# Two-block model kernel: mLSTM convolutions before the HGRN statistics, folded squares, input in four parts

### Which function is being tuned?

```python
def rms_norm(x, g):
    xf = x.astype(jnp.float32)
    y = xf * lax.rsqrt(jnp.mean(xf * xf, axis=-1, keepdims=True) + EPS)
    return (y * g.astype(jnp.float32)).astype(x.dtype)

# first block
h = rms_norm(x, mix_norm)
(u_a, q_b, f_b, i_b, og_b, cx_c, v_c, o_c, ig_c, fg_c, gates) = split(h @ w_in)
y_a = s5_mixer(u_a, ...)
y_b = hgrn2_mixer(q_b, f_b, i_b, og_b, ...)     # ends with rms_norm per head, times silu(og_b)
y_c = mlstm_mixer(cx_c, v_c, o_c, ig_c, fg_c, ...)  # begins with silu(causal_dwconv(cx_c)), 4 taps, 768 channels
merged = sum of sigmoid(g) * (y @ w_branch part)
x = x + merged @ w_out
x = x + conv_ffn(rms_norm(x, ffn_norm))
x = rms_norm(x, final_norm)
# second block: norm and in-projection, pooling and attention, out-projection,
# norm and PEER experts, norm and a gate on a per-layer embedding
```

### Which lines change?

The convolutions of the mLSTM stand before the wait for the HGRN's sums on VectorE, and ScalarE splits more panels ahead of and between the functions that follow. For the norms 1, 2, 3, 6 and 7, GpSimd or VectorE adds the four quarters of the squares into the first (three additions of 128x1024), and TensorE sums 4 tiles instead of 16; for 1, 6 and 7 that sum now stands in the middle of the second panel, and one more panel is split before the square root. x arrives in four DMAs, each with its own semaphore.

```diff
+FOLD = {2: 3, 1: 0, 6: 6, 3: 0, 7: 3}
...
+        def fold(eng, r, sq, q, ready=True):
+            if ready:
+                eng.wait_ge(rms_sq, 4 * r + q + 1)
+            done = folded_dve if eng is nc.vector else folded_pool
+            c, first = slice(4 * q * T, 4 * (q + 1) * T), sq[:, 0:4 * T]
+            eng.tensor_tensor(first, first, sq[:, c], ALU.add).then_inc(done, 1)
+            eng.wait_ge(done, FOLD[r] + q)
...
-            sp.dma_start(res[:], xT).then_inc(x_in, 16)
+            for q in range(4):
+                c = slice(4 * q * T, 4 * (q + 1) * T)
+                sp.dma_start(res[:, c], xT[:, c]).then_inc(x_in[q], 16)
...
+            def folded_sums(r, sq, bank=4):
+                pe.wait_ge(folded_dve if r in (3, 7) else folded_pool, FOLD[r] + 3)
+                for k in range(4):
+                    mm = pe.matmul(ps[:, bank, 0:T], ones, sq[:, k * T:(k + 1) * T], start=(k == 0), stop=(k == 3))
+                mm.then_inc(rms_ss, 1)
...
             def split_residual(n, p, name, r, sq):
-                for j in range(6):
+                for j in range(4):
                     project_split(n + j, p + j, name if j == 0 else None, x=x)
-                square_quarter(r, sq, KD, 0)
-                with pe.Fori(0, 2) as i:
-                    for j in range(6, 10):
+                with pe.Fori(0, 3) as i:
+                    for j in range(4, 8):
                         project_split(n + j, p + j, None, i, x=x)
-                    square_quarter(r, sq, KD, 1, i=i)
-                for j in range(14, KD):
-                    project_split(n + j, p + j, None, x=x)
...
-            split_loop(PANELS["up"], OUT["up"], 2 * FT, tiles="ffn", middle=lambda: square_quarter(1, nx(), KD, 3))
+            project_split(PANELS["up"], OUT["up"], None, tiles="ffn")
+            project_split(PANELS["up"] + 1, OUT["up"] + 1, None, middle=lambda: folded_sums(1, nx()))
+            split_loop(PANELS["up"] + 2, OUT["up"] + 2, 2 * FT - 2)
...
             project_split(PANELS["in2"] + 1, OUT["in2"] + 1, None)
-            sum_squares(2, sq_final, KD)
-            sum_squares(3, nx(), KD, 5)
+            folded_sums(2, sq_final)
+            folded_sums(3, nx(), 5)
...
-            split_loop(PANELS["pq"], OUT["pq"], KD, tiles="ffn2", middle=lambda: square_quarter(6, sq_attn, KD, 3))
+            project_split(PANELS["pq"], OUT["pq"], None, tiles="ffn2")
+            project_split(PANELS["pq"] + 1, OUT["pq"] + 1, None, middle=lambda: folded_sums(6, sq_attn))
+            split_loop(PANELS["pq"] + 2, OUT["pq"] + 2, KD - 2)
...
-            sum_squares(7, nx(), KD)
-            split_loop(PANELS["pg"] + 1, OUT["pg"] + 1, KD - 1)
+            project_split(PANELS["pg"] + 1, OUT["pg"] + 1, None, middle=lambda: folded_sums(7, nx()))
+            split_loop(PANELS["pg"] + 2, OUT["pg"] + 2, KD - 2)
...
# VectorE
-            dve.wait_ge(S["hg_ss"], 1)
-            ... (hg_ms, reciprocal, six products, yb_done: moved behind the loop below)
             for k in range(6):
                 x, w = zt(ZC + k), mca[:, k * T:(k + 1) * T]
                 dve.wait_ge(evac_done, ZC + k + 1)
                 L(ts(w, x, pc("conv_w", 18 + k), pc("conv_b", k), ALU.mult, ALU.add))
                 for d in range(1, 4):
                     last = stt(w[:, d:T], x[:, 0:T - d], pc("conv_w", (3 - d) * 6 + k), w[:, d:T], ALU.mult, ALU.add)
...
+            dve.wait_ge(S["hg_ss"], 1)
+            ... (the same statements)
...
             rests(dve, PANELS["in2"] + 1)
+            for q in range(1, 4):
+                fold(dve, 3, nx(), q)
...
             rests(dve, PANELS["pg"])
-            statistics(7, meanwhile=lambda: rests(dve, PANELS["pg"] + 1))
+            for q in range(1, 4):
+                fold(dve, 7, nx(), q)
+            rests(dve, PANELS["pg"] + 1)
+            statistics(7, meanwhile=lambda: rests(dve, PANELS["pg"] + 2))
...
# ScalarE
-            act.wait_ge(x_in, 16)
-            squares(res, hn1, KD)
+            squares(res, hn1, KD, lambda q: act.wait_ge(x_in[q], 16))
...
             read_ahead(ml_panel(j), ZC + j, 3)
+            read_ahead(ml_panel(j + 3), ZC + j + 3, 1)
             act.wait_ge(S["hg_ms"], 1)
             tell("hg_rt", fn(heq[:, 0:HG * T], heq[:, 0:HG * T], ACT.Sqrt))
-            read_ahead(ml_panel(j + 3), ZC + j + 3, 5)
+            read_ahead(ml_panel(j + 4), ZC + j + 4, 2)
             act.wait_ge(S["ml_conv"], 1)
             tell("ml_ca", fn(mca, mca, ACT.Silu))
+            read_ahead(ml_panel(j + 6), ZC + j + 6, ML_ALL - j - 6)
...
             tell("ml_ln", fn(r1, r1, ACT.Ln))
-            read_ahead(ml_panel(j + 8), ZC + j + 8, ML_ALL - j - 8)
...
# GpSimd
-            rests_loop(pool, PANELS["wout"] + 1, KD)
+            for q, (a, b) in enumerate(((1, 10), (10, 14), (14, KD + 1))):
+                for j in range(a, b):
+                    rests(pool, PANELS["wout"] + j)
+                fold(pool, 1, nx(), q + 1)
...
+            for q in range(1, 4):
+                fold(pool, 2, sq_final, q)
             rests_loop(pool, PANELS["in2"] + 1, 16)
...
-            rests_loop(pool, PANELS["wout2"] + HALF + 1, HALF)
+            for q, (a, b) in enumerate(((1, 5), (5, 7), (7, HALF + 1))):
+                for j in range(a, b):
+                    rests(pool, PANELS["wout2"] + HALF + j)
+                fold(pool, 6, sq_attn, q + 1)
```

More of the change, by code:

```diff
@@ L384, in two_blocks_kernel @@
         gx = [area3(4096 + (4 + k) * T, T) for k in range(2)]
-        x_in, par_in, con_in, mix_in, pos_in, p_in, out_st = (sem(s) for s in (
-            "x_in", "par_in", "con_in", "mix_in", "pos_in", "p_in", "out_st"))
+        par_in, con_in, mix_in, pos_in, p_in, out_st = (sem(s) for s in ("par_in", "con_in", "mix_in", "pos_in", "p_in", "out_st"))
+        x_in = [sem(f"x_in{q}") for q in range(4)]
+        folded_pool, folded_dve = sem("folded_pool"), sem("folded_dve")
         landed = [sem(f"landed{s}") for s in range(4 * SLOTS)]
@@ L1138, in _ @@
                     half_panel(j, g)
-                if j % 2 and j > HALF + 1:
-                    square_quarter(6, sq_attn, KD, (j - HALF) // 2 - 1)
-            split_loop(PANELS["pq"], OUT["pq"], KD, tiles="ffn2", middle=lambda: square_quarter(6, sq_attn, KD, 3))
+            project_split(PANELS["pq"], OUT["pq"], None, tiles="ffn2")
+            project_split(PANELS["pq"] + 1, OUT["pq"] + 1, None, middle=lambda: folded_sums(6, sq_attn))
+            split_loop(PANELS["pq"] + 2, OUT["pq"] + 2, KD - 2)
             n = PANELS["subk"]
@@ L1268, in _ @@
             dve.wait_ge(par_in, 16)
-            dve.wait_ge(x_in, 16)
+            for q in range(4):
+                dve.wait_ge(x_in[q], 16)
             s = [s5s[:, 16 * k:16 * k + 16] for k in range(16)]
@@ L1409, in _ @@
                 tell("hg_oc", dve.tensor_copy(yt(4 + h), ps[:, 5, 0:T]))
-            dve.wait_ge(S["hg_ss"], 1)
-            r6 = heq[:, 0:HG * T]
-            tell("hg_ms", ts(r6.rearrange("p (a t) -> p a t", t=BANK), ps[:, 4:7, :], 1.0 / P, EPS, ALU.mult, ALU.add))
-            dve.wait_ge(S["hg_rt"], 1)
-            L(dve.reciprocal(r6, r6))
-            for h in range(HG):
-                L(stt(yt(4 + h), yt(4 + h), pc("hg_norm", h), r6[:, h * T:(h + 1) * T], ALU.mult, ALU.mult))
-            tell("yb_done", tt(yt(4, 6), yt(4, 6), zt(ZG, 6), ALU.mult))
             for k in range(6):
@@ L1429, in _ @@
                         L(last)
+            dve.wait_ge(S["hg_ss"], 1)
+            r6 = heq[:, 0:HG * T]
+            tell("hg_ms", ts(r6.rearrange("p (a t) -> p a t", t=BANK), ps[:, 4:7, :], 1.0 / P, EPS, ALU.mult, ALU.add))
+            dve.wait_ge(S["hg_rt"], 1)
+            L(dve.reciprocal(r6, r6))
+            for h in range(HG):
+                L(stt(yt(4 + h), yt(4 + h), pc("hg_norm", h), r6[:, h * T:(h + 1) * T], ALU.mult, ALU.mult))
+            tell("yb_done", tt(yt(4, 6), yt(4, 6), zt(ZG, 6), ALU.mult))
             dve.wait_ge(evac_done, ZIF + 1)
@@ L1530, in _ @@
             add_residual(OUT["wout"], KD, "ffn")
-            statistics(1, meanwhile=lambda: rests(dve, PANELS["up"] + 1))
+            rests(dve, PANELS["up"] + 1)
+            statistics(1, meanwhile=lambda: rests(dve, PANELS["up"] + 2))
             N["ff_out"], N["ff_conv"] = Count(dve, S["ff_out"]), Count(dve, S["ff_conv"])
@@ L1539, in ffn_pair @@
                     p = OUT["up"] + 2 * u + half
-                    if (u, half) != (0, 0):
+                    if u or i is not None:
                         rests(dve, PANELS["up"] + 2 * u + half + 1, i, 4)
@@ L1740, in _ @@
                 tile_low(dve, "ffn2", m)
-            statistics(6, meanwhile=lambda: rests(dve, PANELS["pq"] + 1))
+            rests(dve, PANELS["pq"] + 1)
+            statistics(6, meanwhile=lambda: rests(dve, PANELS["pq"] + 2))
             evac.base, evac.k = OUT["pq"], 0
@@ L1758, in _ @@
             for j in range(KD - 1):
-                if j:
+                if j > 1:
```

(10 more changed lines are left out.)

### Where does the old version spend its time?

How to read it: one execution, slowest core, us unless ns; L and a number is a source line. 1 busy time by engine, 2 the same in 40 slices (tenths; PEclk the granted TensorE clock), 3 DMA queues, 4 the chain that set the end, 5 groups by cost and what they waited for, 6 DMA issues and landing times. The chain is left out here.

```text
span 3833.6 us, 71732 instructions
## 1 busy us (share of the span) xinstructions
PE 3682.0 (96%) x22876; PEld 3307.6 (86%) x22876; DVE 1998.4 (52%) x3297; ACT 1729.7 (45%) x2954; POOL 1791.6 (47%) x1285
## 2 busy tenths in 40 slices
PE   7999989899999999998999999899999999999999
PEld 5888878899999999887958999888888788888889
DVE  5644343445577777333544558655555443333345
ACT  2121144544544444555434555455555455555554
POOL 0001154544454544443305456777777455555533
PEclk9999999999999999999999999999999999999999
DMA  4443334465567665664523655577777767677654
GB/s 148 142 148 116 124 106 146 148 205 161 179 220 226 223 213 177 181 192 123 157 95 120 193 170 175 146 187 186 185 187 186 220 215 220 214 219 217 216 169 162
DMA packets 388308, 672.35 MB, mean 175 GB/s; under 512 B 75921, under 2 KB 76049, under 8 KB 385505
## 3 DMA queue, kind: packets, MB, share of 16 engines
q1 hardware_dynamic: 343872, 630.48, 53.1%
q0 software_dynamic: 44320, 40.32, 5.0%
HBM read 649.53 MB, written 21.10 MB: 175 GB/s over the span
## 5 line engine op out<-in xcount | busy, mean ns | idle before, releaser
L440 ACT ACTIVATE whi<-ring 128x512 fp32r<-128x512 f32 x2108 | 1311.8, 631 | 1297.3 <-PE ps L617 712.5
L453 POOL TENSOR_TENSOR wlo<-ring,whi 128x512 fp32r<-128x512 f32 x724 | 967.6, 1337 | 1145.5 <-ACT whi L440 1145.5
L453 DVE TENSOR_TENSOR wlo<-ring,whi 128x512 fp32r<-128x512 f32 x722 | 571.5, 797 | 932.3 <-ACT whi L440 922.9
L615 PE MATMUL ps<-xhl,whi 128*128 128x256 f32 x3440 | 991.3, 288 | 62.7 <-POOL wlo L461 20.5
L616 PE MATMUL ps<-xhl,whi 128*128 128x256 f32 x3440 | 982.9, 286 | 0.0
L617 PE MATMUL ps<-xhl,wlo 128*128 128x256 f32 x3440 | 982.4, 286 | 0.0
L615 PEld LDWEIGHTS ps<-xhl,whi 128*128 128x128 f32 x3440 | 669.5, 195 | 72.8 <-issue 27.2
L616 PEld LDWEIGHTS ps<-xhl,whi 128*128 128x128 f32 x3440 | 669.9, 195 | 0.2
L617 PEld LDWEIGHTS ps<-xhl,wlo 128*128 128x128 f32 x3440 | 669.5, 195 | 0.0
L715 PE MATMUL ps<-whi,xhl 128*128 128x512 f32 x1376 | 537.9, 391 | 9.5 <-DVE xhl L1203 5.3
L716 PE MATMUL ps<-wlo,xhl 128*128 128x512 f32 x1376 | 537.6, 391 | 0.0
(11 more groups left out here) (227 smaller groups left out, 3992.3 us busy)
## 6 DMA issues: line engine op xcount, KB each, us to landing
ring<-stream SPq DMA_DIRECT2D x2380, 256.0 KB, 3.6
gates<-arena POOLq DMA_DIRECT2D x16, 1024.0 KB, 6.7
arena<-gates POOLq DMA_DIRECT2D x32, 512.0 KB, 6.3
gates<-arena POOLq DMA_INDIRECT x256
res<-xT SPq DMA_DIRECT2D x1, 2048.0 KB, 10.5
res<-xT POOLq DMA_DIRECT2D x1, 2048.0 KB, 11.0
outT<-res POOLq DMA_DIRECT2D x1, 2048.0 KB, 10.2
parked<-outT POOLq DMA_DIRECT2D x1, 2048.0 KB, 10.8
```

Source lines behind the costliest of these rows:

```text
L440: act.activation(quarters(whi, g), quarters(ring[:, n % SLOTS, :], g), ACT.Copy).then_inc(w_hi, 1)
L453: eng.tensor_tensor(quarters(wlo, g), quarters(ring[:, n % SLOTS, :], g), quarters(whi, g).bitcast(F32), ALU.subtract).then_inc(done, 1)
L615: pe.matmul(out, whi[:, b], hi, start=start, stop=False, **kw)
```

### How fast was the old version?

| | |
|---|---|
| Time, median of 3 (lowest, highest) | 3823.87 us (3823.08, 3825.71) |
| The profiled execution's own time | 3835.39 us |
| Its span in the trace | 3833.6 us |
| TensorE busy | 3682.0 us (96%) |
| VectorE, ScalarE, GpSimd busy | 52%, 45%, 47% |
| TensorE 540 to 550 us from the start | busy 0.57 us, granted clock 0.50 |
| TensorE 550 to 560 us | busy 10.00 us, granted clock 0.74 |
| DMA mean | 175 GB/s |

### What happened to the run time?

New time over old: 0.9959, so close to no change.

The changed kernel takes 3815.53 us (median of 10 runs, 3809.22 to 3821.03) against 3828.39 us for the kernel before on the same chips (10 runs, 3823.08 to 3838.72): a ratio of 0.9959, 95% interval 0.9949 to 0.9970. It is faster by 12.9 us, not by 44 us, and lies outside the predicted range.

The account below looks back on a forecast made before the run. TensorE, busy for 96% of the span, was taken as the bound: the end moves only where it stops waiting or does less. mLSTM wait 17.4, sums 22 and start 5 us made 44 us less: 3780 us, range 3768 to 3796.

Parts of the forecast that it names:

- The folded sums: Sums of squares, norms 1, 2, 3, 6, 7: 16 matmuls become 4, winning 26 us, less 4 us given back: 22 us.
- gaps of 3.86 us lie between those pairs, so most hide: GpSimd's folds, about 2.99 us like two quarter subtractions, mostly fit the 3.86 us gaps between pairs of those subtractions.
- The load in four parts: Start: with x in quarters the first square starts perhaps 5 us sooner; TensorE's own 9.90 us of sums remain: 5 us.
- The wait of 16.4 us in the mLSTM stage: TensorE's wait for a panel's low parts goes: 16.4 us, plus 2 us of slow clock, less 1 us: 17.4 us.
- the convolutions may overrun VectorE's idle 23 us: mLSTM stage: convolutions slowed by GpSimd's traffic may overrun and hold back the square root: 1 us given back.
- The later statistics: Sums 1, 6, 7: statistics come one panel later; the panel after next may wait 1 to 2 us each: 4 us back.
- The strongest way to end slower: Fifteen folds and three delayed statistics each stall TensorE about 3 us, the 16.4 us wait only moves: about 3835 us; slower 0.02.

### Why was the prediction wrong?

The forecast was 44 us less (3780 us, 3768 to 3796); measured were 12.9 us less (3815.53 against 3828.39 us). Another 4.5 us of the miss lie in the start of the sum: three runs of the kernel before gave 3823.87 us, ten gave 3828.39 us. The main cause: GpSimd's additions that fold the squares stood in its queue directly ahead of the low parts (what is left of the weights beside their high parts) of the panel of weights that TensorE needed next, and waited there for a square of ScalarE. TensorE then waited 2.5 to 4.5 us in front of four panels and ran part of the next ones, behind three of these waits, at half clock (1.2 instead of 2.4 GHz), and this gave back what the shorter sums won. With the same additions moved behind one more panel's low parts the kernel took 3801.94 us, 13.6 us less; with the additions left out (TensorE then sums only 4 of the 16 tiles), 3794.18 us, 21.4 us less; with the sums of 16 tiles put back everywhere, 3815.36 us, the same as the change.

- **The folded sums, forecast 22 us (26 less 4).** They brought nothing: 3815.53 us with them, 3815.36 us with the old sums. Without the additions the short sums brought 21.2 us (3794.18 us), so the 22 us were there, and the step that failed is "gaps of 3.86 us lie between those pairs, so most hide". The gap is long enough for a fold of 2.4 us, but an engine works its queue in order, so what counts is when the fold's input is there: the square came about 3 us into the gap, just when ScalarE began to split the next panel, and the fold then ran in the time of that panel's low parts. At norm 1 a memset of 1.82 us, which ran in that gap before, was pushed behind the fold as well. In the panel stretches around norms 1 and 6 the change lost 6.5 and 7.2 us; with the folds moved, 0.7 and 0.7 us. At norms 2 and 3 the stretch gave 8.5 us of the 10.4 us; there TensorE waits for VectorE's low parts whether there are folds or not (at the longest 8.5 us before, 10.1 us with the folds, 8.4 us without). Even in their better place the folds cost 7.8 us (3801.94 against 3794.18 us).
- **The load in four parts, forecast 5 us.** Near: TensorE's first matmul starts at 9.23 us instead of 13.70 us, and the stretch up to the mLSTM stage is 4.2 us shorter in the trace.
- **The wait of 16.4 us in the mLSTM stage, forecast 17.4 us with the slow clock and 1 us given back.** The mechanism was right, the size too large: the wait is gone and the stretch is 15.1 us shorter in the trace. That the convolutions may overrun VectorE's idle 23 us was priced at 1 us. They took 30 us, from 470 to 500 us, as most of the operations last three times as long while GpSimd subtracts, and ScalarE could split the next panel only after the late square root. TensorE waited 5.7 us there, and 8.2 us of work after it ran at a granted clock of 0.67. With a few taps left out the waits fell to 1.4 us and the stretch gave 19.0 us, but the whole time fell by 1.7 us only, within the noise, and with all taps and the folds moved one trace gave 18.4 us. So the overrun is shown and its price is not. The trace before held the warning, three taps there beside GpSimd's subtractions and three without:

```profile
524.16 4.28 DVE L1209 SCALAR_TENSOR_TENSOR arena<-arena,par 128x255 f32<-128x255 f32 x3
534.70 1.52 DVE L1209 SCALAR_TENSOR_TENSOR arena<-arena,par 128x255 f32<-128x255 f32 x3
```

- **The later statistics, "may wait 1 to 2 us each", 4 us given back for three.** Right in kind. In sum it was near: without the additions 4.8 us of the 26 us were missing. One by one it was not: the fourth up panel waited 4.49 us, since its split stands on ScalarE behind a silu that needs the statistics, and a panel at granted clock 0.65 followed. With the statistics of norm 1 early again (and its sum cut to four tiles) the wait was gone and the stretch gave 5.2 us, all that twelve matmuls are worth; of the whole time 3.6 us of that showed. At norm 7 a wait of 3.25 us like it stands, also without any fold (3.24 us); no run took it away. At norm 6 no wait is over 0.7 us without folds.
- **The cost of a wait.** But for 2 us behind the 16.4 us wait, all prices were lengths of waits. A wait of 4.5 us cost another 2.6 us in the next panel (8.40 instead of 5.80 us), in which nothing waits.

The strongest way to end slower, as it was written, was made of these very stalls, at 15 folds and three statistics. It came true at four folds and at two statistics. Its time of about 3835 us doesn't follow from its own figures: 18 stalls of 3 us, 26 and 5 us won and nothing in the mLSTM stage give about 3847 us.

Not settled: the load and the mLSTM part, forecast at 22.4 us together, brought 13.6 us alone by the medians and 16.4 us by the spans, while their two stretches brought 19.4 us. About 3 us were lost in later stretches where the instructions are the same, one of them where the clock fell after a wait that both kernels have; why it fell in one and not in the other was not tried. The other 3 us lie between medians and profiled executions.

The Trainium skill bears on two of these points. The page "SBUF — State Buffer", section "SBUF: two separate sides", says that VectorE, in a two-port performance mode or with two SBUF inputs, and a GpSimd operation that reads SBUF take one pair of ports by an exclusive lock for a whole instruction. The trace agrees for the taps, which have two inputs from SBUF: 1.43 us beside GpSimd's subtractions and 0.5 us without. The page "PSUM — Partial Sum Buffer", section "Engine vs sequencer instructions", says that the queues of ScalarE, VectorE and GpSimd are strictly first in, first out. The trace agrees: a low part whose high part was there near 2098.8 us started only at 2100.68 us, behind the fold.

### What carries over to other kernels?

Before a helper operation is put into an engine's idle time, ask what that idle time waits for and when the helper's own input arrives: behind a wait that ends late, it delays everything in the queue, and a place one step later can cost far less (here 13.6 us between the two). Work taken off the bound engine is won only as far as the engines that feed it are ahead. Count each new wait of TensorE with the slower panel after it.

### What was not expected of the hardware?

- Short waits were enough for the clock to fall. In the changed kernel a wait of 2.80 us at 2102.4 us was followed by a panel at a granted clock of 0.77, which took 7.30 us where one without a wait takes 5.80 us; a wait of 2.47 us some 16 us later was followed by a panel of 5.83 us.

```profile
2102.40:2109.70 7.30, 7.28 (x48) 7.30 (x49) 2.90 (x5) 2.80 (x5) 3.29 (x3) 0.77 0.57 181
```

- VectorE's scaling with one input tensor from SBUF (128x256, 0.41 us alone) also took 1.27 us beside GpSimd, not only the operations with two inputs.
